# Nineteen products of a cleared buffer ahead of the first data, and two steps moved ahead in the memory's key stage

## The chip, the core and the metric

The kernel runs on one core of a Trainium2 chip. The core has a matrix engine, TensorE (PE), whose weights are loaded by a queue of its own (PEld), and VectorE (DVE), ScalarE (ACT) and GpSimd (POOL); SyncE (SP) issues most of the DMA transfers. Each engine runs its own instructions strictly in order, and they wait for each other by semaphores. The metric is the device time of one execution in microseconds (us), the median of several.

## What is computed

One layer of a hybrid encoder trunk, for two request groups with shared weights (1024 and 512 tokens, model width 1024, a memory of 256 tokens for each group). The change lies in the first stage, the keys and values of the memory for the cross-attention; the rest follows it on the same engines.

```python
def rmsnorm(x, g):
    xf = x.astype(jnp.float32)
    r = lax.rsqrt(jnp.mean(xf * xf, axis=-1, keepdims=True) + EPS)
    return (xf * r * g.astype(jnp.float32)).astype(x.dtype)

def memory_cross_attention(hn, mem, norm_mem_g, w_q, w_kv, w_xo):
    mn = rmsnorm(mem, norm_mem_g)
    k, v = jnp.split(mn @ w_kv, 2, axis=-1)
    ...

def trunk(x, mem, ...):
    xn = rmsnorm(h, norm_mix_g[l])
    h = h + hybrid_mixer(xn, w_in[l], ...)
    h = h + memory_cross_attention(rmsnorm(h, ...), mem, ...)
    h = h + swiglu(rmsnorm(h, ...), w_gate_up[l], w_down[l])
    return rmsnorm(h, norm_final_g)
```

## The kernel before

Every dense product is made of three: each float32 operand is split into a rounded high part and a rest, and `product` (lines 859 to 861) issues weight rest by data high, weight high by data rest, weight high by data high, each 128x128 by up to 512 columns, accumulated in one PSUM bank.

**Weights.** They come in slots of 128x1024 (512 KB) that alternate between two halves. SP loads slot n into half n % 2 of `WR` (`weights`, line 401) once the slot two earlier has been split. On ACT `hi(m, q)` (lines 1340 to 1347) waits for that load and for the number q of finished results on PE (`res`), since it overwrites a half of `WHI` that PE has read; it copies `WR` to `WHI`. On DVE `lo(m)` (line 1841) waits for that and writes the rest to `WLO`, which frees `WR` for the next load and lets PE use the slot.

**The memory's stage.** `MEM` is loaded in four transfers. ACT and DVE split its eight row tiles, times the norm's gain, into `MN`; PE multiplies each of 16 weight slots by `MN`. Slots 0 to 7 are the keys: `key(n)` (24 products of 512 columns) into bank n % 4, so that key(4) and later ones wait until DVE has emptied the bank (`evac`). `key_out(n)` (line 1943) multiplies the bank by the norm's factor `RM` into one of two halves of `KVS`, which SP stores to scratch memory (line 441); key_out(n) waits for the store of key_out(n - 2). Slots 8 to 15 are the values: `value(half, j)`, four parts of six products each, into banks 0 to 3 and 4 to 7; the four parts of value(0, 0) wait for key_out(4) to key_out(7).

**The norm's factor.** ACT squares `MEM` (`mem_square`, line 1368), DVE adds the squares up in `MACC` (`mem_sum`, line 1934). PE sums over partitions (lines 994 and 996, "the memory's sums"); ACT takes the root (`root`, line 1356), which needs another table of functions; DVE refines it by Newton's step (lines 1831 to 1854) and only then runs key_out(0).

**In between.** ACT and DVE also prepare the tokens' eight tiles (`x_tile`, lines 1340, 1376, 1960 and 1966), and DVE computes some parameters of the state-space branch (`parameters`, lines 1871 to 1882). On SP, tiles 2 and 3 of the tokens are loaded into the room of `MEM`, so that their loads wait for all eight squares; the loads of the weight slots 4 and 5 stand behind them in the queue. A store of `KVS` stands behind the load of a later slot there.

The order of all this is written by hand: the order of the statements in the functions of each engine is the order of its instructions.

Of the kernel before, what the change touches and what calls it, by code (L numbers as in the profile page):

```python
# [18 lines left out]
F32 = mybir.dt.float32  # L19
F32R = mybir.dt.float32r  # L20
# [5 lines left out]
P = 128  # L26
D = 1024
KT = D // P
T_PROMPT, T_SAMPLE = 1024, 512
T = T_PROMPT + T_SAMPLE  # L30
BLK = 512
NB = T // BLK
NMEM = 256
M2 = 2 * NMEM
# [82 lines left out]
def build(nc, io, scratch):  # L117
# [42 lines left out]
    def at(name, kb, shape, dt=F32):  # L160

        assert w0 + kb * K + 4 * math.prod(shape) <= nc.sbuf_usable_end, name
        return nc.alloc_sbuf_tensor_at(name, [P] + shape, dt, offset=w0 + int(kb * K))
# [8 lines left out]
    MSQ = at("MSQ", 80, [2, M2])  # L172
    KVS = at("KVS", 32, [2, M2])
    VVH, VVL = at("VVH", 78, [4, M2], F32R), at("VVL", 48, [4, M2], F32R)
    RM = at("RM", 84, [M2])
    NT0 = at("NT0", 86, [BLK])
    PA = at("PA", 88, [16, GD])

# [90 lines left out]
    PS = [nc.alloc_psum_tensor(f"bank{i}", [P, BLK], F32) for i in range(8)]  # L269
# [3 lines left out]
    def S(name):  # L273
        if name not in sem:
            sem[name] = nc.alloc_semaphore(name)
        return sem[name]
# [24 lines left out]
    def blk(b):  # L301
        return slice(b * BLK, (b + 1) * BLK)
# [5 lines left out]
    def key_bank(n):  # L308

        return PS[n % 4]  # L310
# [544 lines left out]
    def _(pe):  # L855
        def product(out, w, x, first, last, onto=False):

            pe_mm = nc.tensor.matmul
            pe_mm(out, w[1], x[0], start=first, stop=False, skip_group_check=onto)  # L859
            pe_mm(out, w[0], x[1], start=False, stop=False, skip_group_check=onto)  # L860
            return pe_mm(out, w[0], x[0], start=False, stop=last, skip_group_check=onto)  # L861

        def wts(par, c):

            return WHI[:, par, c * P:(c + 1) * P], WLO[:, par, c * P:(c + 1) * P]
# [99 lines left out]
        def key(n):  # L965

            pe.wait_ge(wlo, n + 1)
            if n >= 4:
                pe.wait_ge(evac, n - 3)
            for k in range(KT):  # L970
                if n == 0:
                    pe.wait_ge(S("mem_lo"), k + 1)
                last = product(key_bank(n)[:], wts(n % 2, k), (MN[:, 0, k, :], MN[:, 1, k, :]), k == 0, k == KT - 1)
            last.then_inc(res, 1)

        def value(half, j):
# [10 lines left out]
                                   (WHI[:, par, cols], WLO[:, par, cols]), k == 0, k == KT - 1)  # L987
            last.then_inc(res, 1)

        key(0)  # L990
        key(1)
        pe.wait_ge(S("consts_in"), 7 * 16)
        pe.wait_ge(S("mem_acc"), KT)
        nc.tensor.matmul(PS[6][:], ones[:], MACC[:], start=True, stop=True).then_inc(S("mem_sums"), 1)
        for m in range(M2 // P):
            last = nc.tensor.matmul(PS[7][:, m:m + 1], MACC[:, m * P:(m + 1) * P], ones[:, 0:1],
                                    start=True, stop=True)
        last.then_inc(S("mem_sums"), 1)
        for n in range(2, KT):
            key(n)  # L1000
        for j in range(4):
            value(0, j)
# [77 lines left out]
        for q in range(GROUPS // QUAD):  # L1080
            pe.wait_ge(s5b_in(q), 96 if q > 1 else 48)
            for g in range(QUAD):
# [7 lines left out]
                for d in (1, 0):  # L1090
                    last = nc.tensor.matmul((out[:, ::-1] if d else out).rearrange("p (s t) -> p s t", t=2),  # L1091
                                            WO[q][:, g, d, :], H[:, :, d * GROUPS + QUAD * q + g, :],
                                            start=False, stop=d == 0)
# [217 lines left out]
        for g in range(2):  # L1311
            n, s, d = G_ENTRIES * g, G_STEPS * g, CHUNKS * g
# [25 lines left out]
    def _(act):  # L1338
        def copy(out, in_, scale=1.0):
            return nc.scalar.activation(out, in_, ACT.Copy, scale=scale)  # L1340

        def hi(m, q, i=0, each=0, di=1):

            par = m % 2
            act.wait_ge(raw[par], 16 * (m // 2 + 1) + 16 * di * i)
            act.wait_ge(res, q + each * i)
            copy(WHI[:, par, :], WR[:, par, :]).then_inc(whi, 1)
# [6 lines left out]
        def root(out, in_):  # L1354

            return nc.scalar.activation(out, in_, ACT.Abs_reciprocal_sqrt, scale=1.0 / D, bias=epsc[:, 0:1])
# [7 lines left out]
        def mem_square(k):  # L1364

            if k >= 2:
                act.wait_ge(S("mem_acc"), k - 1)
            nc.scalar.activation(MSQ[:, k % 2, :], MEM[:, k, :], ACT.Square).then_inc(S("mem_sq"), 1)
# [22 lines left out]
        for k in range(4, KT):  # L1391
            mem_square(k)
        hi(3, 2)
        act.wait_ge(S("consts_in"), 7 * 16)
        act.wait_ge(S("mem_sums"), 1)
        root(RM[:], PS[6][:]).then_inc(S("mem_root"), 1)
        act.wait_ge(S("mem_sums"), 2)
# [13 lines left out]
        for n in range(3, 2 * KT):  # L1411
            if n == KT + 4:
                values_hi(0)
            hi(n + 1, n)
            if n in X_SLOT:
                x_tile(X_SLOT[n])
            if n == KT + 4:
                act.wait_ge(S("angles"), 2)
                nc.scalar.activation(PA[:, 9, :], PA[:, 9, :], ACT.Sin).then_inc(S("sines"), 1)
                nc.scalar.activation(PA[:, 10, :], PA[:, 10, :], ACT.Sin).then_inc(S("sines"), 1)  # L1420
            if n == KT + 5:
                for b in range(NB):
                    act.wait_ge(S("sums"), b + 1)
                    root(RB[:, blk(b)], PS[b][:]).then_inc(S("root"), 1)
# [11 lines left out]
        with loop(nc.scalar, 2) as i:  # L1436
            for par in range(2):
                act.wait_ge(S(f"kv_stored{par}"), 192 * i)
            for jj in range(2):
                j = 2 * i + jj  # L1440
                for part in range(3):
# [7 lines left out]
                    if part == 2:  # L1449
                        if jj == 1:  # L1450
                            act.wait_ge(S("tables_made"), 32 * i)
                        for b in range(NB):
                            n = NB * jj + b
# [314 lines left out]
        for g in range(2):  # L1768
            n, s, d, r = G_ENTRIES * g, G_STEPS * g, CHUNKS * g, G_RAWS * g
# [50 lines left out]
    def _(dve):  # L1820
        step = Count(S("vector_step"))

        def then(ins):

            step.up(ins)
            dve.wait_ge(step.sem, step.n)

        V = nc.vector
# [8 lines left out]
        def lo(m, di_i=0):  # L1837

            par = m % 2
            dve.wait_ge(whi, m + 1 + di_i)  # L1840
            V.tensor_tensor(WLO[:, par, :], WR[:, par, :], WHI[:, par, :].bitcast(F32), ALU.subtract  # L1841
                            ).then_inc(wlo, 1)
# [95 lines left out]
        def key_out(n):  # L1938

            dve.wait_ge(res, n + 1)  # L1940
            if n >= 2:
                dve.wait_ge(S(f"kv_stored{n % 2}"), 16 * (n // 2))
            V.tensor_tensor(KVS[:, n % 2, :], key_bank(n)[:], RM[:], ALU.mult).then_inc(evac, 1)

# [12 lines left out]
        def x_tile(k):  # L1957
# [9 lines left out]
            else:  # L1967
                V.tensor_copy(ACC[:], SQ[:, 0, :]).then_inc(S("x_acc"), 1)

        lo(0)  # L1970
        dve.wait_ge(S("gains_in"), 16)
        for k in range(KT):
# [8 lines left out]
        for k in range(4, KT):  # L1981
            mem_sum(k)
        lo(3)
        dve.wait_ge(S("mem_root"), 1)
        newton(RM[:], PS[6][:], NT0).then_inc(S("mem_rms"), 1)
        dve.wait_ge(S("mem_rms"), 1)
# [5 lines left out]
        for n in range(3, 2 * KT):  # L1992
            if n == KT + 4:
                values_out(0)
            lo(n + 1)
            if n <= KT:
                key_out(n - 1)
            if n in X_SLOT:
                x_tile(X_SLOT[n])
            if n == 6:  # L2000
                parameters(0)
                parameters(1)
            if n == KT + 3:
                parameters(2)
            if n == KT + 5:
                parameters(3)
                parameters(4)
            if n == 2 * KT - 1:
                parameters(5)
                parameters(6)  # L2010
            if n == KT + 6:
                for b in range(NB):
                    dve.wait_ge(S("root"), b + 1)
                    newton(RB[:, blk(b)], PS[b][:], NT0).then_inc(S("rms"), 1)
                    dve.wait_ge(S("rms"), b + 1)
# [36 lines left out]
        with loop(V, 2) as i:  # L2052
            step.enter(i, 2)
            for jj in range(2):
# [35 lines left out]
                for b in range(NB):  # L2090
                    n = NB * jj + b
# [593 lines left out]
        for g in range(2):  # L2685
            n, s, d, r = G_ENTRIES * g, G_STEPS * g, CHUNKS * g, G_RAWS * g
# [157 lines left out]
```

## Time and profile before

| | us |
|---|---|
| median of 3 runs | 2411.2 (2410.23 to 2412.22) |
| the profiled execution | 2410.73 |
| its span, first to last instruction | 2408.8 |
| PE busy | 2384.1 |
| DVE busy | 1657.3 |
| ACT busy | 746.8 |

The span is the part of the profiled execution that the records cover; 1.9 us lie around it. Times within the profile are counted from its start. An engine that is busy nearly all of the span sets the time; another one matters only where this one waits for it, and a timeline row gives such an idle time and what ended it in brackets.

### The profile page before, as it was taken

What the parts mean: (1) busy time and instruction counts of PE and PEld (TensorE: products, weight loads), DVE (VectorE), ACT (ScalarE), POOL (GpSimd) and SP (SyncE); (2) the same over time, 40 slices, a digit from 0 to 9 for tenths busy, and PEclk for the clock granted to TensorE, in tenths of its full rate; (3) what the DMA queues carried; (4) which work ended last, traced back from release to release, by engine and by line L of the source; (5) the groups of instructions that cost most, each with busy time, mean ns of one, the idle gap of its engine ahead of it and who ended that gap; (6) DMA issues with size and microseconds to landing.
All of it is one profiled execution on the core that took longest, in us unless ns stands there. A gap on an engine that the chain in (4) does not pass through costs nothing.

```text
span 2408.8 us, 33626 instructions
## 1 busy us (share of the span) xinstructions
PE 2384.1 (99%) x12204; PEld 2168.1 (90%) x12204; DVE 1657.3 (69%) x3026; ACT 746.8 (31%) x1253; POOL 261.6 (11%) x263
## 2 busy tenths in 40 slices
PE   8999999999999999999999999999999999999998
PEld 7788888888889888888889999999999999999997
DVE  7735564578875982451563787888788787777776
ACT  6401111222323321220342254433333333333333
POOL 0068880000000210000000000001001000000000
PEclk9999999999999999999999999999999999999999
DMA  7533336632218532232332122223233622222222
GB/s 249 167 117 84 91 81 180 184 112 87 87 69 276 198 134 101 83 108 76 125 94 88 44 70 70 87 100 107 91 104 108 254 70 74 77 72 84 77 77 77
DMA packets 145599, 267.26 MB, mean 111 GB/s; under 512 B 46656, under 2 KB 90176, under 8 KB 145472
## 3 DMA queue, kind: packets, MB, share of 16 engines
q1 hardware_dynamic: 138512, 244.05, 30.9%
q0 software_dynamic: 5664, 18.36, 2.0%
q10 hardware_dynamic: 1296, 3.17, 0.4%
q8 instruction: 79, 1.29, 0.2%
q14 instruction: 48, 0.39, 0.1%
HBM read 200.55 MB, written 67.08 MB: 111 GB/s over the span
## 4 chain that ended last, share of the span: by engine, by line
PE 93%; DVE 3%; ACT 1%; DMA 1%; issue 1%; SPq 0%; DVEq 0%; ACTq 0%
PE bank L859 30%; PE bank L861 30%; PE bank L860 30%; PE bank L1091 1%; ACT PB L1589 1%; DVE PT L1846 1%; DVE PB L2358 1%; PE bank L1048 1%; PE bank L1089 0%; DVE ON L1846 0%; DMA scratch_L<-LL 0%; DVE smx L2350 0%; DMA scratch_KV<-KVS 0%; ACT ON L1340 0%; DMA MEM<-memT 0%
## 5 line engine op out<-in xcount | busy, mean ns | idle before, releaser
L859 PE MATMUL bank<-XN,WLO 128*128 128x512 f32 x1200 | 468.0, 390 | 0.8 <-issue 0.8
L861 PE MATMUL bank<-XN,WHI 128*128 128x512 f32 x1200 | 466.9, 389 | 0.0
L860 PE MATMUL bank<-XN,WHI 128*128 128x512 f32 x1200 | 466.8, 389 | 0.0
L859 PE MATMUL bank<-XH,EL 128*128 128x384 f32 x1232 | 412.1, 334 | 0.0
L860 PE MATMUL bank<-XL,EH 128*128 128x384 f32 x1232 | 411.5, 334 | 0.0
L861 PE MATMUL bank<-XH,EH 128*128 128x384 f32 x1232 | 411.5, 334 | 0.0
L859 PEld LDWEIGHTS bank<-XN,WLO 128*128 128x128 f32 x1200 | 225.3, 188 | 47.8 <-issue 1.6
L860 PEld LDWEIGHTS bank<-XN,WHI 128*128 128x128 f32 x1200 | 225.3, 188 | 47.5 <-issue 0.5
L861 PEld LDWEIGHTS bank<-XN,WHI 128*128 128x128 f32 x1200 | 225.3, 188 | 46.8
L859 PE MATMUL bank<-AF,EL 128*128 128x384 f32 (+2 forms) x704 | 236.7, 336 | 0.5 <-DVE HR L2512 0.3
L861 PE MATMUL bank<-AF,EH 128*128 128x384 f32 (+2 forms) x704 | 235.6, 335 | 0.0
L860 PE MATMUL bank<-AF,EH 128*128 128x384 f32 (+2 forms) x704 | 235.5, 335 | 0.0
L859 PEld LDWEIGHTS bank<-XH,EL 128*128 128x128 f32 x1232 | 231.2, 188 | 0.3
L860 PEld LDWEIGHTS bank<-XL,EH 128*128 128x128 f32 x1232 | 231.2, 188 | 0.3
L861 PEld LDWEIGHTS bank<-XH,EH 128*128 128x128 f32 x1232 | 231.2, 188 | 0.0
L1340 ACT ACTIVATE EH<-RAW 128x512 fp32r<-128x512 f32 x219 | 137.9, 630 | 252.3 <-PE bank L861 252.3
L1340 ACT ACTIVATE WHI<-WR 128x1024 fp32r<-128x1024 f32 x92 | 97.1, 1055 | 353.6 <-PE bank L861 334.6
L1340 ACT ACTIVATE EH<-SW 128x512 fp32r<-128x512 f32 x176 | 110.7, 629 | 226.1 <-PE bank L861 170.4
L2512 DVE TENSOR_TENSOR HR<-bank,HR 128x384 f32<-128x384 f32 x304 | 158.6, 556 | 32.0 <-PE bank L861 31.1
L2389 DVE TENSOR_TENSOR EL<-SW,EH 128x512 fp32r<-128x512 f32 x176 | 121.5, 690 | 71.2 <-ACT EH L1340 66.3
L1841 DVE TENSOR_TENSOR WLO<-WR,WHI 128x1024 fp32r<-128x1024 f32 x92 | 121.6, 1322 | 65.1 <-ACT WHI L1340 53.1
L2389 DVE TENSOR_TENSOR EL<-RAW,EH 128x512 fp32r<-128x512 f32 x219 | 150.9, 690 | 21.6 <-ACT EH L1340 14.3
(290 smaller groups left out, 3697.4 us busy)
## 6 DMA issues: line engine op xcount, KB each, us to landing
RAW<-W_all SPq DMA_DIRECT2D x131, 512.0 KB, 3.5
WR<-W_all SPq DMA_DIRECT2D x92, 512.0 KB, 4.5
scratch_G<-GS SPq DMA_DIRECT2D x16, 768.0 KB, 3.7
XS<-xT SPq DMA_DIRECT2D x8, 768.0 KB, 5.8
scratch_CO<-COS SPq DMA_DIRECT2D x8, 768.0 KB, 3.7
COL<-scratch_CO SPq DMA_DIRECT2D x8, 768.0 KB, 4.2
G2L<-scratch_G SPq DMA_DIRECT2D x8, 768.0 KB, 5.7
G1L<-scratch_G SPq DMA_DIRECT2D x8, 768.0 KB, 7.2
```

The lines of the kernel that those rows point to most:

```text
L859: pe_mm(out, w[1], x[0], start=first, stop=False, skip_group_check=onto)
L860: pe_mm(out, w[0], x[1], start=False, stop=False, skip_group_check=onto)
L861: return pe_mm(out, w[0], x[0], start=False, stop=last, skip_group_check=onto)
L1048: last = nc.tensor.matmul(PS[bank0 + h][:, g * NC:(g + 1) * NC], VT[par][:, d, 2 * h + g, :], one(U, 2 * it + g), start=True, stop=True)
L1091: last = nc.tensor.matmul((out[:, ::-1] if d else out).rearrange("p (s t) -> p s t", t=2), WO[q][:, g, d, :], H[:, :, d * GROUPS + QUAD * ...
L1340: return nc.scalar.activation(out, in_, ACT.Copy, scale=scale)
L1589: nc.scalar.activation(PB[:, par, lt, :], PS[2 * par + lt // 2][:, (lt % 2) * NMEM:(lt % 2 + 1) * NMEM], ACT.Exp, scale=SCALE, bias=snm[:, ...
L1841: V.tensor_tensor(WLO[:, par, :], WR[:, par, :], WHI[:, par, :].bitcast(F32), ALU.subtract).then_inc(wlo, 1)
L1846: return V.tensor_tensor(out, full, part.bitcast(F32), ALU.subtract)
L2358: V.tensor_scalar(PB[:, par, lt, :], PB[:, par, lt, :], sri[:, par, lt:lt + 1], None, ALU.mult).then_inc(S("probs"), 1)
L2389: V.tensor_tensor(EL[p][:], src, EH[p][:].bitcast(F32), ALU.subtract).then_inc(S("entry_lo"), 1)
L2512: V.tensor_tensor(h, PS[4 + r][:, 0:HB], h, ALU.add).then_inc(S("down_added"), 1)
```

## The change

- DVE first clears a new tile `ZEROS` (128x512), which shares the room of `RM`. PE, as its first work, waits for that and issues 19 products of `ZEROS` by itself into bank 7, whose results nobody reads.
- On PE key(2) goes ahead of the memory's sums, which stood between key(1) and key(2).
- On ACT hi(4, 3), which waits for slot 4's load and for the end of key(2), goes ahead of the two roots; on DVE lo(4) goes ahead of Newton's steps. The loops that had them leave them out.

```diff
--- before.py
+++ after.py
@@ -172,7 +172,7 @@
     MSQ = at("MSQ", 80, [2, M2])
     KVS = at("KVS", 32, [2, M2])
     VVH, VVL = at("VVH", 78, [4, M2], F32R), at("VVL", 48, [4, M2], F32R)
-    RM = at("RM", 84, [M2])
+    RM, ZEROS = at("RM", 84, [M2]), at("ZEROS", 84, [BLK], F32R)
     NT0 = at("NT0", 86, [BLK])
     PA = at("PA", 88, [16, GD])
 
@@ -987,8 +987,12 @@
                                    (WHI[:, par, cols], WLO[:, par, cols]), k == 0, k == KT - 1)
             last.then_inc(res, 1)
 
+        pe.wait_ge(S("vector_step"), 1)
+        for _ in range(19):
+            nc.tensor.matmul(PS[7][:], ZEROS[:, 0:P], ZEROS[:], start=True, stop=True)
         key(0)
         key(1)
+        key(2)
         pe.wait_ge(S("consts_in"), 7 * 16)
         pe.wait_ge(S("mem_acc"), KT)
         nc.tensor.matmul(PS[6][:], ones[:], MACC[:], start=True, stop=True).then_inc(S("mem_sums"), 1)
@@ -996,7 +1000,7 @@
             last = nc.tensor.matmul(PS[7][:, m:m + 1], MACC[:, m * P:(m + 1) * P], ones[:, 0:1],
                                     start=True, stop=True)
         last.then_inc(S("mem_sums"), 1)
-        for n in range(2, KT):
+        for n in range(3, KT):
             key(n)
         for j in range(4):
             value(0, j)
@@ -1391,6 +1395,7 @@
         for k in range(4, KT):
             mem_square(k)
         hi(3, 2)
+        hi(4, 3)
         act.wait_ge(S("consts_in"), 7 * 16)
         act.wait_ge(S("mem_sums"), 1)
         root(RM[:], PS[6][:]).then_inc(S("mem_root"), 1)
@@ -1411,7 +1416,8 @@
         for n in range(3, 2 * KT):
             if n == KT + 4:
                 values_hi(0)
-            hi(n + 1, n)
+            if n > 3:
+                hi(n + 1, n)
             if n in X_SLOT:
                 x_tile(X_SLOT[n])
             if n == KT + 4:
@@ -1967,6 +1973,7 @@
             else:
                 V.tensor_copy(ACC[:], SQ[:, 0, :]).then_inc(S("x_acc"), 1)
 
+        then(V.memset(ZEROS[:].bitcast(F32), 0.0))
         lo(0)
         dve.wait_ge(S("gains_in"), 16)
         for k in range(KT):
@@ -1981,6 +1988,7 @@
         for k in range(4, KT):
             mem_sum(k)
         lo(3)
+        lo(4)
         dve.wait_ge(S("mem_root"), 1)
         newton(RM[:], PS[6][:], NT0).then_inc(S("mem_rms"), 1)
         dve.wait_ge(S("mem_rms"), 1)
@@ -1992,7 +2000,8 @@
         for n in range(3, 2 * KT):
             if n == KT + 4:
                 values_out(0)
-            lo(n + 1)
+            if n > 3:
+                lo(n + 1)
             if n <= KT:
                 key_out(n - 1)
             if n in X_SLOT:
```

PE, from the last products of key(1) to the first of key(2), the memory's sums (`MACC` by `ones`) between; one piece of the difference:

```order
 L860 MATMUL bank<-MN,WHI 128x512
 L861 MATMUL bank<-MN,WHI 128x512
-L994 MATMUL bank<-MACC,ones 128x512
-L996 MATMUL bank<-ones,MACC 128x1 x4
 L859 MATMUL bank<-MN,WLO 128x512
 L860 MATMUL bank<-MN,WHI 128x512
```

They now follow the 24 products of key(2).

ACT before, from hi(1) to the first tokens' tile; each WHI row is one `hi`:

```order
L1340 ACTIVATE WHI<-WR 128x1024
L1368 ACTIVATE MSQ<-MEM 128x512 x4
L1340 ACTIVATE WHI<-WR 128x1024
L1368 ACTIVATE MSQ<-MEM 128x512 x4
L1340 ACTIVATE WHI<-WR 128x1024
L1356 ACT_TABLE_LOAD
L1356 ACTIVATE RM<-bank,epsc 128x512
L1356 ACTIVATE rcol<-bank,epsc 128x4
L1340 ACTIVATE WHI<-WR 128x1024
```

ACT now:

```order
L1344 ACTIVATE WHI<-WR 128x1024
L1372 ACTIVATE MSQ<-MEM 128x512 x4
L1344 ACTIVATE WHI<-WR 128x1024
L1372 ACTIVATE MSQ<-MEM 128x512 x4
L1344 ACTIVATE WHI<-WR 128x1024 x2
L1360 ACT_TABLE_LOAD
L1360 ACTIVATE RM<-bank,epsc 128x512
L1360 ACTIVATE rcol<-bank,epsc 128x4
L1344 ACTIVATE XN<-XS_72,gains 128x1536
L1380 ACTIVATE SQ<-XS_72 128x1536
```

The fifth hi stood behind the two roots; it stands ahead of the table load that they need.

DVE before, from lo(3) on; the rows of lines 1831 to 1854 are Newton's steps, each KVS row is key_out:

```order
L1841 TENSOR_TENSOR WLO<-WR,WHI 128x1024
L1831 TENSOR_TENSOR NT_84<-RM 128x512
L1852 SCALAR_TENSOR_TENSOR NT_84<-bank,NT_84 128x512
L1834 TENSOR_SCALAR NT_84<-NT_84 128x512
L1854 TENSOR_TENSOR RM<-RM,NT_84 128x512
L1831 TENSOR_TENSOR NT_84<-rcol 128x4
L1852 SCALAR_TENSOR_TENSOR NT_84<-bank,NT_84 128x4
L1834 TENSOR_SCALAR NT_84<-NT_84 128x4
L1854 TENSOR_TENSOR rcol<-rcol,NT_84 128x4
L1943 TENSOR_TENSOR KVS<-bank,RM 128x512 x2
L1841 TENSOR_TENSOR WLO<-WR,WHI 128x1024
L1943 TENSOR_TENSOR KVS<-bank,RM 128x512
```

DVE now:

```order
L1847 TENSOR_TENSOR WLO<-WR,WHI 128x1024 x2
L1837 TENSOR_TENSOR NT_85<-RM 128x512
L1858 SCALAR_TENSOR_TENSOR NT_85<-bank,NT_85 128x512
L1840 TENSOR_SCALAR NT_85<-NT_85 128x512
L1860 TENSOR_TENSOR RM<-RM,NT_85 128x512
L1837 TENSOR_TENSOR NT_85<-rcol 128x4
L1858 SCALAR_TENSOR_TENSOR NT_85<-bank,NT_85 128x4
L1840 TENSOR_SCALAR NT_85<-NT_85 128x4
L1860 TENSOR_TENSOR rcol<-rcol,NT_85 128x4
L1949 TENSOR_TENSOR KVS<-bank,RM 128x512 x3
L1966 SCALAR_TENSOR_TENSOR XN<-XS_72,gains,XN 128x1536
L1974 COPY ACC<-SQ 128x1536
```

lo(4) stood between key_out(1) and key_out(2); it follows lo(3), and three key_out follow one another.

## Rows read from the trace of the kernel before

**Rows 1.** The page: busy time of each engine, share of the span, instructions
```profile
PE 2384.1 (99%) x12204; PEld 2168.1 (90%) x12204; DVE 1657.3 (69%) x3026; ACT 746.8 (31%) x1253; POOL 261.6 (11%) x263
```

**Rows 2.** Timeline of PE: start us, us, engine, line, operation [idle before]
```profile
8.28 0.77 PE L859 MATMUL bank<-MN,WLO 128*128 128x512 f32 x1 [8.28 <-DVE MN L1974]
...
14.39 0.41 PE L861 MATMUL bank<-MN,WHI 128*128 128x512 f32 x1
14.64 0.40 PE L859 MATMUL bank<-MN,WLO 128*128 128x512 f32 x1
...
16.69 0.39 PE L859 MATMUL bank<-MN,WLO 128*128 128x512 f32 x1
...
24.15 0.48 PE L859 MATMUL bank<-MN,WLO 128*128 128x512 f32 x1
```

**Rows 3.** Timeline of all engines, 12 to 25 us, and one of ACT
```profile
12.69 1.23 DVE L1841 TENSOR_TENSOR WLO<-WR,WHI 128x1024 fp32r<-128x1024 f32 x1
...
15.08 0.63 ACT L1368 ACTIVATE MSQ<-MEM 128x512 f32<-128x512 f32 x1 [0.16 <-DVE MACC L1934]
...
16.95 1.06 ACT L1340 ACTIVATE WHI<-WR 128x1024 fp32r<-128x1024 f32 x1 [1.24 <-PE bank L861]
...
21.41 0.80 SPq L412 DMA_DIRECT2D XS<-xT  x2
...
22.38 1.06 ACT L1340 ACTIVATE WHI<-WR 128x1024 fp32r<-128x1024 f32 x1 [1.05 <-PE bank L861]
...
23.58 1.28 ACT L1356 ACT_TABLE_LOAD   x1
23.99 1.06 SPq L401 DMA_DIRECT2D WR<-W_all  x2
...
29.96 1.06 ACT L1340 ACTIVATE WHI<-WR 128x1024 fp32r<-128x1024 f32 x1 [4.24 <-PE bank L861]
```

**Rows 4.** Transfers issued at 0.87, 23.99, 29.75, 55.24: count, KB, us to landing
```profile
WR<-W_all SPq DMA_DIRECT2D x1, 512.0 KB, 3.6
...
WR<-W_all SPq DMA_DIRECT2D x1, 512.0 KB, 5.6
...
scratch_KV<-KVS SPq DMA_DIRECT2D x1, 256.0 KB, 2.7
...
scratch_KV<-KVS SPq DMA_DIRECT2D x1, 256.0 KB, 5.8
```

**Rows 5.** Timeline of DVE, 29 to 62 us
```profile
29.03 1.29 DVE L1943 TENSOR_TENSOR KVS<-bank,RM 128x512 f32<-128x512 f32 x2
31.05 1.23 DVE L1841 TENSOR_TENSOR WLO<-WR,WHI 128x1024 fp32r<-128x1024 f32 x1 [0.73 <-ACT WHI L1340]
32.49 0.69 DVE L1943 TENSOR_TENSOR KVS<-bank,RM 128x512 f32<-128x512 f32 x1 [0.22 <-DMA scratch_KV<-KVS]
...
36.49 1.23 DVE L1841 TENSOR_TENSOR WLO<-WR,WHI 128x1024 fp32r<-128x1024 f32 x1 [0.71 <-ACT WHI L1340]
...
47.37 1.23 DVE L1841 TENSOR_TENSOR WLO<-WR,WHI 128x1024 fp32r<-128x1024 f32 x1 [0.22 <-ACT WHI L1340]
...
53.61 1.23 DVE L1841 TENSOR_TENSOR WLO<-WR,WHI 128x1024 fp32r<-128x1024 f32 x1
...
61.11 0.69 DVE L1943 TENSOR_TENSOR KVS<-bank,RM 128x512 f32<-128x512 f32 x1 [1.14 <-DMA scratch_KV<-KVS]
```

**Rows 6.** Timeline of PE at 61.85 us
```profile
61.85 0.50 PE L859 MATMUL bank<-WHI,MN 128*128 128x512 f32 x1 [0.71 <-DVE KVS L1943]
```

**Rows 7.** Groups by line, DVE: count, busy us, mean ns
```profile
L2637 DVE MEMSET FA<- 128x768 f32 x1 | 0.7, 698 | 0.1
```

**Rows 8.** Timeline of PE at 439.63; busy time by stretch, PEclk the granted clock
```profile
439.63 0.38 PE L1034 MATMUL bank<-WK,BBL 128*16 128x128 f32 x2 [1.78 <-DVE LL L2141]
...
441.00:442.00 1.00, 1.00 (x7) 0.72 (x6) 1.00 (x5) 0.00 (x0) 0.00 (x0) 0.53 1.16 342
...
444.00:445.00 1.00, 1.00 (x6) 1.00 (x6) 0.71 (x4) 0.66 (x3) 0.00 (x0) 0.76 0.73 187
```

## The prediction

> **What bounds the kernel now.** Read first the page's busy times: TensorE (PE) is busy 2384.1 us of a span of 2408.8 [rows 1]. It is the bound, so whatever delays it early is hardly ever won back; all that this change touches lies in the first 67 us, and I read that stretch in order of time. The starts of the matmuls come next [rows 2]: 14 products of one shape take from 8.28 to 14.39, 0.436 us each, and the nine from 14.64 to 16.69 take 0.228 each. 512 columns in 0.436 us is 1.17 GHz, the lower of the clock's two levels (1.2 and 2.4 GHz); 0.228 us is the upper one with a little loss. PE had done nothing before 8.28. So 14 products of key(0) cost 14 x 0.208 = 2.9 us too much. Third, the chain of ScalarE (ACT), VectorE (DVE) and the loads in the same stretch [rows 3], and how long its transfers take to land [rows 4]. Last, DVE from 31 to 62 us [rows 5] and what PE does beside it [rows 6]: DVE is idle for 0.2 to 0.7 us at a time, so it has next to nothing to give, and at 61.85 PE waits for it already.
>
> **The zero products.** The memset of 512 columns costs 0.70 x 512/768 = 0.47 us by the nearest row [rows 7]; DVE has no other work before 5.6 us, so it costs nothing. When PE reaches its first instruction no row shows; SyncE's and ACT's first instructions stand near 0.9 us, so I estimate PE's start at 1.5 us. If the clock rises after the same 6.11 us of products as before [rows 2], 14 products in 6.1 us and 5 at 0.228 end near 8.75, 0.45 us after the first data. key(0) then takes 24 x 0.228 = 5.46 us and ends near 14.2. Its successor could not start much sooner: the second weight slot is split at 12.69 + 1.23 = 13.92 [rows 3]. key(1) began at 16.69 before, so PE is 2.5 us ahead here.
>
> This is where a rule of the skill speaks for the change. The rows show the half-speed start [rows 2]. The Trainium skill (TensorE: Matmul & The Clock Gate, "Part 1: The HAM clock gate") says that the throttled clock is the default and that activity releases it; this trace agrees. If the rule alone decided, the time would fall by that 2.5 us, which is rival E below, with a price worked out from the rows.
>
> **What the 2.5 us are worth to the loads.** hi(2) (the third slot's copy) waited for key(0) until 16.95; the ACT work ahead of it ends at 15.08 + 0.63 = 15.71 [rows 3]. So it starts 1.24 us sooner, not 2.5. lo(2), the last four squares and sums, and with them the wait on SyncE's queue that lets the x tiles overwrite MEM, all follow by 1.24. The x loads go at 21.41 - 1.24 = 20.17. Behind them in the queue come the three parameter loads and then the load of the fifth slot, at 23.99 - 1.24 = 22.75. It takes 5.6 us to land [rows 4], behind the 1.5 MB of the x tiles: 28.35. Before it landed at 29.59 and hi(4) started at 29.96, after key(2), whose end was the later of the two. That load's lateness cost nothing then.
>
> **hi(4) ahead of the roots: the step that decides.** PE finishes key(2) near 14.2 + 2 x 5.46 = 25.1, so hi(4)'s other condition comes long before 28.35. But ACT works in order. Until the load has landed, the table load and the two roots are queued behind hi(4), and behind them Newton's steps on DVE, key_out(0) and so the emptying of bank 0 for key(4). In the trace the hi that stood directly ahead of the roots started at 22.38, and key_out(0) at 29.03 [rows 3], 6.65 us later. Now that hi starts at 28.4: key_out(0) at 35.05, 6.0 us later than before. It ends at 35.73 and key(4) starts at 35.8, where it started at 24.15 + 2 x 5.48 = 35.1 [rows 2]. PE is done with key(2) at 25.1; the sums took no more than 2.0 us (key(1) ended near 16.69 + 5.46 = 22.15, key(2) began at 24.15 [rows 2]), so key(3) ends near 32.6. PE then waits 3.2 us, and its lead has become 0.7 us of delay.
>
> A rule speaks against this order too. Between the end of that hi (23.44) and the table load at 23.58 there is 0.14 us, and the load itself is 1.28 us [rows 3]. The Trainium skill (ScalarE: Activation LUTs, "What ACT_TABLE_LOAD costs") adds a drain of 1.38 us to each switch of tables; by it the roots would come up to 1.4 us later still and the time be near 2418.7. The trace shows no such gap, so it is taken as nothing.
>
> **lo(4) ahead, and what it uncovers.** DVE ran lo(4) at 31.05 [rows 5], while the store of key_out(0) landed (2.7 us [rows 4]). Now lo(4) is done before the roots, DVE goes from key_out(1) straight to key_out(2), which reuses the first half of KVS, and waits for that store: 35.75 + 2.7 = 38.45, key_out(2) at 38.5 where it was 32.49, again 6.0 later. From there DVE's work is one row behind another. Before it had idle of 0.71 ahead of lo(5) and 0.22 ahead of each of lo(6) and lo(7) [rows 5]; 1.15 us in all, and that is all that it can make good. lo(5) comes at 36.49 + 6.0 - 0.71 = 41.8 and is done at 43.0, so key(5) waits another 1.8 us after key(4)'s end at 41.25. lo(7) comes at 47.37 + 6.0 - 1.15 = 52.2, 4.85 late. Between it and key_out(7) there is no slack of DVE's own: lo(7), key_out(5), the first parameters, lo(8), then the weight load that waits for lo(8) and the store queued behind it on SyncE, whose landing (5.8 us [rows 4]) key_out(7) awaits, idle for 1.14. So key_out(7) moves from 61.11 to 65.96, and the product of the value stage that waits for it from 61.85 to 66.7 [rows 5, 6]. PE gets there from key(5) at 43.05 with three keys (16.4), a short wait for lo(8) (done at 59.7) and three quarters of a value tile (4.1), at 63.8: it waits 2.9 where the row says 0.71. After that place DVE and ACT are led by PE again, and the delay of 4.85 us goes through to the end. On its own that is 2410.73 + 4.85 = 2415.6 for the profiled execution, which lay 0.5 under the median.
>
> **The clock after the new stall.** No row shows a 2.9 us wait. The nearest is the one of 1.78 us at 439.63, followed by a granted clock of 0.53 from 441 to 442 and of 0.76 from 444 to 445, with two rows of 0.50 between [rows 8]: the sum of what is missing, 0.47 + 0.50 + 0.50 + 0.24, is 1.7 us. The 0.71 wait at 61.85 was followed by none. Ends: nothing, or a stretch like the 6.11 us of the start, 2.9. I take 1.7, by the row of 1.78. A fall after the waits before key(4) and key(5) would be hidden, since PE then waits less later. **The sum: 2410.73 + 4.85 + 1.7 = 2417.3 us.**
>
> **The rivals.**
> A, the forecast: chance 0.45.
> B, the clock holds through the wait: 2415.6, chance 0.25. For it: 0.71 us did no harm; against it: the row of 1.78.
> C, transfers land sooner. A weight load issued into idle queues took 3.6 us, 2.0 less [rows 4]; key_out(7)'s store may land sooner too, worth at most DVE's idle of 1.14. Together 4.85 - 3.1 leaves 2412.5, with one of the two about 2413.6. Against it: the x tiles stand ahead of the load as before. Chance 0.12.
> D, the zero products don't do what they should (PE starts late, or the clock does not rise before the data). Then hi(2) keeps its 16.95, everything above is 1.24 later: 2416.8 without, 2418.5 with the drop. Chance 0.08.
> E, faster: the lead reaches the end. Its place is hi(4)'s start; it needs key_out(0) out of the way by key(3)'s end at 32.6, so hi(4) no later than about 25, the load landed 2.3 us after its issue; and DVE's lag must vanish before key_out(7). No load in the rows lands that fast. It gives 2410.73 - 2.5 = 2408.2. Chance 0.10.
>
> **How the numbers follow.** The likeliest is A, 2417.3. The range takes in C's lower end and, above, the forecast with D's 1.24 and the longest drop less what is already in the sum (1.2): 2412.5 to 2419.7. It leaves out E. Some 0.2% (4.8 us) is what a measurement of this kernel can tell from no change, so slower means above 2416.0. A and D lie there, and a third of B, whose 2415.6 is on the line: 0.45 + 0.08 + 0.08 = 0.61. Within: the rest of B, C and nearly all of E, 0.37. Faster by over 4.8 us: 0.02, since even E saves half of it.
>
> **What will show it.** Right: matmuls 0.23 us apart from key(0) on; hi(2) near 15.7; hi(4) released by the landing of its load near 28.4 and not by PE; the table load near 29.5; key_out(0) near 35; PE waits for KVS before key(4), for WLO before key(5), and 2 to 3 us for KVS near 66.7; DVE without idle from 38.5 to 62; a granted clock of 0.5 somewhere from 66 to 70. Wrong: hi(4) released by PE near 25, or a first wait of PE that is shorter than 1 us at key(4), would leave E; DVE idle between lo(5) and lo(8) would mean that the lag is made good; a loss that arises after 110 us is not mine.

## The result, and the profile of the changed kernel

| | before | changed |
|---|---|---|
| median of 12 runs | 2411.14 us (2409.03 to 2412.95) | 2415.86 us (2414.89 to 2417.05) |
| the profiled execution | 2410.73 | 2416.88 |
| its span | 2408.8 | 2414.3 |

The ratio is 1.002, with a 95% interval of 1.0012 to 1.0027: the change makes the kernel slower by 4.7 us. The forecast was 2417.3 in a range of 2412.5 to 2419.7.

The timeline of all engines at the start, first the memset on DVE, then PE's rows, which answer to [rows 2] (start us, us, engine, line, operation, count, [idle before]):

```profile
1.04 0.48 DVE L1976 MEMSET ZEROS<- 128x512 f32 x1 [1.04 <-PEq L2839]
...
1.58 6.20 PE L992 MATMUL bank<-ZEROS 128*128 128x512 f32 x19 [1.58 <-DVE ZEROS L1976]
...
8.36 0.47 PE L859 MATMUL bank<-MN,WLO 128*128 128x512 f32 x1 [0.58 <-DVE MN L1981]
```

The 19 products run from 1.58 to 7.78, and the clock is up before the data: the next start after 8.36 is at 8.67 and from there on one every 0.23 us, where before 14 products took 0.436 each. key(1) begins at 14.04 (16.69 before).

ACT's timeline of the changed kernel, which answers to [rows 3]:

```profile
15.70 1.04 ACT L1344 ACTIVATE WHI<-WR 128x1024 fp32r<-128x1024 f32 x1
...
19.97 1.05 ACT L1344 ACTIVATE WHI<-WR 128x1024 fp32r<-128x1024 f32 x1
28.98 1.06 ACT L1344 ACTIVATE WHI<-WR 128x1024 fp32r<-128x1024 f32 x1 [7.97 <-DMA WR<-W_all]
30.06 1.28 ACT L1360 ACT_TABLE_LOAD   x1
```

The load that the third of these rows waits for, in SyncE's timeline, and its landing (count, KB, us), as in [rows 3, 4]:

```profile
22.78 0.91 SPq L401 DMA_DIRECT2D WR<-W_all  x2
...
WR<-W_all SPq DMA_DIRECT2D x1, 512.0 KB, 6.2
```

hi(2) starts at 15.70 and hi(3) at 19.97 without a wait. hi(4), the third row, waits 7.97 us, and not for PE: for its load, issued at 22.78 and landed 6.2 us later at 28.98. The table load stands right behind it, and the root behind that. That order is the change's.

DVE's timeline, which answers to [rows 5] (each KVS row is key_out, the first of them two; each WLO row is a lo):

```profile
30.07 1.23 DVE L1847 TENSOR_TENSOR WLO<-WR,WHI 128x1024 fp32r<-128x1024 f32 x1 [7.80 <-ACT WHI L1344]
...
35.50 1.29 DVE L1949 TENSOR_TENSOR KVS<-bank,RM 128x512 f32<-128x512 f32 x2
38.53 0.69 DVE L1949 TENSOR_TENSOR KVS<-bank,RM 128x512 f32<-128x512 f32 x1 [1.73 <-DMA scratch_KV<-KVS]
...
41.73 1.22 DVE L1847 TENSOR_TENSOR WLO<-WR,WHI 128x1024 fp32r<-128x1024 f32 x1
...
51.99 1.22 DVE L1847 TENSOR_TENSOR WLO<-WR,WHI 128x1024 fp32r<-128x1024 f32 x1
54.21 0.69 DVE L1949 TENSOR_TENSOR KVS<-bank,RM 128x512 f32<-128x512 f32 x1 [0.99 <-DMA scratch_KV<-KVS]
...
65.58 0.68 DVE L1949 TENSOR_TENSOR KVS<-bank,RM 128x512 f32<-128x512 f32 x1
```

lo(4) waits 7.80 us for hi(4), key_out(0) comes at 35.50 instead of 29.03, key_out(2) waits 1.73 us for the store of key_out(0), and from 38.53 to key_out(7) at 65.58 DVE is idle for 0.99 us alone, at key_out(5). Before, that same stretch (32.49 to 61.11) had 2.3 us of idle in it, 1.15 ahead of lo(5) to lo(7) and 1.14 ahead of key_out(7).

PE's timeline: its two waits, which answer to [rows 6], and the first product of the stage after the memory's:

```profile
36.34 0.76 PE L859 MATMUL bank<-MN,WLO 128*128 128x512 f32 x1 [3.90 <-DVE KVS L1949]
...
66.32 0.50 PE L859 MATMUL bank<-WHI,MN 128*128 128x512 f32 x1 [0.95 <-DVE KVS L1949]
...
109.91 0.47 PE L859 MATMUL bank<-XN,WLO 128*128 128x512 f32 x1 [0.76 <-issue]
```

The kernel before, PE's timeline at that same product:

```profile
105.43 0.47 PE L859 MATMUL bank<-XN,WLO 128*128 128x512 f32 x1 [0.76 <-issue]
```

PE waits 3.90 us at key(4) and 0.95 at the product that needs key_out(7). PE enters the next stage at 109.91 instead of 105.43, 4.48 us late. That is the loss of the change, and it is complete by then. The two spans differ by 5.5 us: the other 1.0 arises later (see the last section). Another 0.65 us of the 6.15 between the two profiled executions lies outside the spans.

The busy time by stretch, PE's first, with the granted clock in the third column from the end:

```profile
36.00:38.00 2.00, 1.66 (x4) 1.40 (x5) 0.79 (x2) 2.00 (x2) 0.00 (x0) 0.50 0.83 166
...
42.00:44.00 2.00, 2.00 (x9) 1.62 (x8) 2.00 (x3) 0.00 (x0) 0.00 (x0) 0.87 0.09 10
```

After the wait of 3.90 us the granted clock is at 0.5 until past 42 us: the first 14 of key(4)'s 24 products run at half pace, one every 0.43 us. From 43 us on it is 1.00 again, and after the wait at 66.32 it stays there.

### The profile page after: what moved, and what is told of

Read it like the earlier page. It is cut to its first block, busy times and chain, and to the rows that moved or that the text cites. A ratio compares the mean times of both kernels' runs of the same rounds, so it can differ in the third digit from the quotient of the medians.

```text
span 2414.3 us, 33666 instructions
## 1 busy us (share of the span) xinstructions
PE 2390.6 (99%) x12223; PEld 2172.4 (90%) x12223; DVE 1658.2 (69%) x3027; ACT 746.4 (31%) x1253; POOL 263.4 (11%) x263
## 3 DMA queue, kind: packets, MB, share of 16 engines
q8 instruction: 79, 1.29, 0.2%
## 4 chain that ended last, share of the span: by engine, by line
PE 91%; DVE 4%; ACT 1%; DMA 1%; issue 1%; SPq 0%; DVEq 0%; ACTq 0%
PE bank L859 30%; PE bank L861 30%; PE bank L860 30%; PE bank L1095 1%; ACT PB L1595 1%; DVE PT L1852 1%; DVE PB L2367 1%; DMA scratch_L<-LL 0%; PE bank L1093 0%; DVE ON L1852 0%; PE bank L1052 0%; DMA scratch_KV<-KVS 0%; DVE smx L2359 0%; DMA WR<-W_all 0%; ACT ON L1344 0%
```

## The experiments

Two theories were put to the test. The queue theory: hi(4) holds the roots until its load has landed, and DVE carries the lag to key_out(7). Against it: the zero products or key(2)'s place cost by themselves, or PE's clock in key(4) is the loss. The kernel before was run again beside each four kernels, with a median of 2411.37 us in the first four and 2411.1 in the others. The medians are of 11 runs each (moves_alone: 8). Beside them I give PE's entry into the next stage, the row that read 105.43 before and 109.91 after the change, since an execution's later stages add differences of their own. An entry comes from one execution, whose own time stands in the last column: for zeros_alone, zeros_key2, lo4_back and tile_first it was the fastest of the 11, by 0.9 to 2.1 us below the median, and for the change it lay 1.0 above. How much the entry varies between executions of one kernel was not measured, so small differences of it prove nothing.

| kernel | us, median | ratio to before, 95% | PE's entry, us | that execution, us |
|---|---|---|---|---|
| before | 2411.14 | | 105.43 | 2410.73 |
| the change | 2415.86 | 1.0012 to 1.0027 | 109.91 | 2416.88 |
| zeros_alone | 2410.04 | 0.9986 to 1.0004 | 102.93 | 2409.12 |
| zeros_key2 | 2411.66 | 0.9994 to 1.0012 | 105.07 | 2410.25 |
| moves_alone | 2418.08 | 1.0014 to 1.0035 | 111.45 | 2418.62 |
| clock_kept | 2416.93 | 1.0014 to 1.0032 | 109.44 | 2416.38 |
| load4_early | 2412.68 | 0.9997 to 1.0015 | 105.73 | 2412.65 |
| lo4_back | 2416.92 | 1.0016 to 1.0034 | 109.50 | 2415.62 |
| tile_first | 2414.31 | 1.0006 to 1.0024 | 107.64 | 2412.19 |
| squares_first | 2408.45 | 0.9979 to 0.9997 | 102.05 | 2408.58 |

### The zero products alone

The edit against the kernel before; the buffer and its memset, as in the change, are left out here:

```diff
+        pe.wait_ge(S("vector_step"), 1)
+        for _ in range(19):
+            nc.tensor.matmul(PS[7][:], ZEROS[:, 0:P], ZEROS[:], start=True, stop=True)
         key(0)
         key(1)
```

> The kernel before with the 19 zero products alone; key(2), hi(4) and lo(4) stay where they were. Queue theory (the loss of the change comes from hi(4) standing ahead of the roots until its load lands, and from DVE's lag behind it): there is no loss here. key(0) runs 0.23 us a product, hi(2) starts at 15.7 instead of 16.95, squares, sums, roots and key_out follow 1.24 us sooner, PE's wait for key_out(7) comes at about 60.6, and the time is 1.2 us below the kernel before: 2409.9. Rival, the zero products themselves cost (they hold the first data back, or bring no clock): 2411.1 or more. Rival, the lead of 2.5 us reaches the end: 2408.6.

2410.04 us, and PE enters the next stage 2.5 us sooner. The timelines of PE and, below it, of ACT:

```profile
20.91 1.10 PE L997 MATMUL bank<-MACC,ones 128*128 128x512 f32 x2 [1.28 <-DVE MACC L1937]
...
28.79 1.06 ACT L1343 ACTIVATE WHI<-WR 128x1024 fp32r<-128x1024 f32 x1 [4.56 <-DMA WR<-W_all]
```

PE waits 1.28 us for the sums of squares. hi(4) waits for its load here too, but nothing urgent stands behind it. The zero products do not cost: a loss of over 0.04%, 1 us, lies outside the interval. How much they gain stays open, as the interval includes 1. The median fits the 1.2 us of the queue theory; the entry fits the 2.5 us of the second rival, since key(2) starts 1.5 us sooner (22.66) and PE's wait for key_out(7) is gone in this profile.

### The zero products and key(2)

The edit against the kernel with the zero products alone:

```diff
         key(0)
         key(1)
+        key(2)
         ...
-        for n in range(2, KT):
+        for n in range(3, KT):
```

> The zero products and key(2) ahead of the sums; hi(4) and lo(4) stay behind the roots. Queue theory: the roots are free to run at the end of the sums near 26.8, key_out(0) ends near 31, key(4) starts near 32.7, two us ahead of the kernel before; the load of slot 4 is waited for by hi(4) alone, with nothing urgent behind it. key_out(2) comes near 33.6 (32.5 before), DVE makes the 1.15 us good by lo(7), so key_out(7) is where it was and PE waits there for 2.5 to 2.9 us: 2411.1, or 2410.0 if the store ahead of key_out(7) lands sooner, or up to 1.7 more if the clock falls in that wait. Rival, key(2)'s place is the loss: near 2415.

2411.66 us, entry at 105.07: the time is near the 2411.1 that was expected, and nothing like 2415. The roots run ahead of hi(4), as the timeline of ACT shows; below it two rows of PE's:

```profile
26.20 1.28 ACT L1360 ACT_TABLE_LOAD   x1 [5.21 <-PE bank L998]
...
29.13 1.06 ACT L1344 ACTIVATE WHI<-WR 128x1024 fp32r<-128x1024 f32 x1 [0.80 <-DMA WR<-W_all]
...
34.12 0.50 PE L859 MATMUL bank<-MN,WLO 128*128 128x512 f32 x1 [1.64 <-DVE WLO L1845]
...
61.46 0.50 PE L859 MATMUL bank<-WHI,MN 128*128 128x512 f32 x1 [1.18 <-DVE KVS L1947]
```

The table load starts at 26.20, where the changed kernel has it at 30.06. The waits were forecast elsewhere: key(4) starts at 34.12 and not near 32.7, since lo(4) comes behind key_out(1). PE waits 1.64 us for it there and 1.18 for key_out(7), at 61.46 (61.85 before), where 2.5 to 2.9 were expected. The lead of PE ends in waits for DVE. By the entries of these profiles key(2)'s place costs 2.1 us against the zero products alone (102.93), and the place of hi(4) and lo(4) the other 4.8.

### The moves alone

The edit against the changed kernel; the buffer and its memset go too:

```diff
-        pe.wait_ge(S("vector_step"), 1)
-        for _ in range(19):
-            nc.tensor.matmul(PS[7][:], ZEROS[:, 0:P], ZEROS[:], start=True, stop=True)
         key(0)
         key(1)
         key(2)
```

> The change without the zero products and the memset; both moves stay. Queue theory: hi(2) waits for key(0) again (16.95), the x loads and slot 4's load go 1.24 us later, it lands 1.24 later, and the whole chain behind hi(4) with it: 1.2 us above the changed kernel, 2417.1. Rival, the zero products cost something of their own: near or below 2415.9. Rival, what is lost is PE's own time (its clock and its lead, not DVE's chain): PE is 2.5 us later from the start, 2418.4.

2418.08 us, between the 2417.1 of the queue theory and the 2418.4 of the last rival, and nearer to the rival. Its trace does not bear out the way to that number: in this execution the clock rose by itself after eight slow products, hi(2) started at 15.86, and the load landed at 28.30, no later than in the changed kernel. What its trace does show is the term that the changed kernel lacked, in PE's timeline and the busy time by stretch behind the second of the waits (granted clock third from the end):

```profile
35.67 0.47 PE L859 MATMUL bank<-MN,WLO 128*128 128x512 f32 x1 [1.80 <-DVE KVS L1946]
...
66.26 0.65 PE L859 MATMUL bank<-WHI,MN 128*128 128x512 f32 x1 [2.84 <-DVE KVS L1946]
...
66.00:67.00 1.00, 0.74 (x2) 0.64 (x3) 1.00 (x2) 0.00 (x0) 0.00 (x0) 0.73 0.59 174
67.00:68.00 1.00, 1.00 (x4) 0.71 (x4) 1.00 (x2) 0.00 (x0) 0.00 (x0) 0.50 0.99 399
...
70.00:71.00 1.00, 1.00 (x6) 0.82 (x5) 0.77 (x1) 1.00 (x2) 0.00 (x0) 1.00 0.27 111
```

After 1.80 us at key(4) the clock held, PE came to the value stage on time, waited 2.84 us for key_out(7), and the clock fell to 0.5. From that product to the next stage it took 111.45 - 66.26 = 45.19 us, against 105.43 - 61.85 = 43.58 before: 1.6 us. The same trace speaks against the last rival: key(1) began at 15.60, 1.6 us later than in the change, yet PE starts the product that waits for key_out(7) at 66.26, where the change has 66.32. PE's later start does not reach that place. The interval of its ratio overlaps that of the change.

### The clock kept up

```diff
         for n in range(3, KT):
             key(n)
+            for _ in range(16 if n == 3 else 0):
+                nc.tensor.matmul(PS[5][:], MN[:, 0, 0, 0:P], MN[:, 0, 0, :], start=True, stop=True)
```

> The changed kernel with 16 products of memory data into an unused bank between key(3) and key(4), 3.6 us at full pace, so that PE has work in its 3.9 us wait and the granted clock does not fall to 0.5 from 36 to 42 us. The kernel's output is the same. Queue theory: DVE's chain from key_out(2) to key_out(7) sets the time, key(4) at half pace was hidden under it, and PE only waits longer for key_out(7) at 66.3: 2415.9, or up to 1.7 more if the clock falls there instead. Clock theory (the loss is the 24 products of key(4) at 0.43 instead of 0.23 us): 2411 to 2413.

2416.93 us, entry at 109.44, 0.5 us sooner than with the change; the median is 1.1 above it, and the two intervals of the ratio overlap. The wait at key(4) is all but filled and the clock stays, as PE's timeline and one stretch of key(4) show:

```profile
36.17 0.47 PE L859 MATMUL bank<-MN,WLO 128*128 128x512 f32 x1 [0.29 <-DVE KVS L1951]
...
42.79 0.50 PE L859 MATMUL bank<-MN,WLO 128*128 128x512 f32 x1 [0.90 <-DVE WLO L1849]
...
60.13 0.50 PE L859 MATMUL bank<-WHI,MN 128*128 128x512 f32 x1 [0.73 <-DVE WLO L1849]
...
65.87 0.50 PE L859 MATMUL bank<-WHI,MN 128*128 128x512 f32 x1 [1.35 <-DVE KVS L1951]
...
38.00:40.00 2.00, 2.00 (x11) 1.64 (x10) 1.69 (x2) 0.65 (x1) 0.00 (x0) 1.00 0.62 223
```

PE waits instead for lo(5), lo(8) and key_out(7); with the 0.29 left at key(4) that is 0.29 + 0.90 + 0.73 + 1.35 = 3.3 us. The half-speed stretch of key(4) was hidden under DVE's chain; the clock theory's 2411 to 2413 did not come. (That theory priced all 24 products of key(4); only 14 were slow, worth 2.9 us, which would give 2413.)

### Slot 4's load earlier

```diff
         weights(3, 1)
+        weights(4, 0)
         sp.wait_ge(S("mem_lo"), KT)
         ...
-            weights(n + 2, n % 2)
+            if n > 2:
+                weights(n + 2, n % 2)
```

> The changed kernel with one load moved on SyncE's queue: slot 4's weights go straight behind slot 3's, ahead of the wait for the squares and of the x tiles. Queue theory: it lands near 22, hi(4) is released by the end of key(2) near 25.1 instead of the load at 28.98, the table load starts near 26.3, key_out(0) ends near 32.4, key(4) starts near 32.6 with hardly a wait, DVE's lag of 2.6 at key_out(2) shrinks by 1.15 to 1.5 at lo(7): 2411.5 to 2412.6, three to four us below the changed kernel. Rival, the load is not what holds hi(4) or DVE lags for another reason: near 2415.9. Rival, with the load early the lead of PE reaches the end: 2408.6.

2412.68 us, entry at 105.73: by the entry 4.2 us of the 4.5 are back, by the medians 3.2 of the 4.7, and the interval of the ratio includes 1. The timeline of ACT at hi(4), and of PE at two of its waits:

```profile
25.24 1.06 ACT L1346 ACTIVATE WHI<-WR 128x1024 fp32r<-128x1024 f32 x1 [4.34 <-PE bank L863]
...
32.59 0.47 PE L861 MATMUL bank<-MN,WLO 128*128 128x512 f32 x1 [0.24 <-DVE KVS L1951]
...
62.13 0.50 PE L861 MATMUL bank<-WHI,MN 128*128 128x512 f32 x1 [1.31 <-DVE KVS L1951]
```

hi(4) now waits for PE and starts at 25.24; key(4) starts at 32.59 with a wait of 0.24. This settles what held the roots. And in its trace stands the second half of the mechanism: with PE 2.5 us ahead at key(4), it is 0.3 behind the kernel before at key_out(7), 62.13. The lead of PE does not reach the end even with the load there.

### lo(4) back behind key_out(1)

```diff
         lo(3)
-        lo(4)
         ...
-            if n > 3:
-                lo(n + 1)
+            lo(n + 1)
```

> The changed kernel with lo(4) back between key_out(1) and key_out(2); hi(4) stays ahead of the roots. Theory of the prediction, that the move of lo(4) uncovers the store of key_out(0): lo(4) now fills the 1.73 us that DVE waits for it, so key_out(2) starts at 38.5 as in the changed kernel; ahead of Newton's steps lo(4) filled a wait too. DVE's chain is the same and so is the time, 2415.9 within 0.5; key(4) starts some 1.5 us later for its weights, which is hidden. Rival, lo(4)'s place costs by itself: the time falls by 1.2 or more, 2414.7 or below. Rival, PE's start of key(4) decides: 2417.4.

2416.92 us, 1.1 above the change, where it should have been within 0.5; entry at 109.50, 0.4 sooner. DVE's timeline:

```profile
36.54 1.21 DVE L1847 TENSOR_TENSOR WLO<-WR,WHI 128x1024 fp32r<-128x1024 f32 x1
38.11 0.69 DVE L1949 TENSOR_TENSOR KVS<-bank,RM 128x512 f32<-128x512 f32 x1 [0.36 <-DMA scratch_KV<-KVS]
...
41.32 1.22 DVE L1847 TENSOR_TENSOR WLO<-WR,WHI 128x1024 fp32r<-128x1024 f32 x1
```

lo(4) runs in the wait for the store: key_out(2) still starts at 38.11, after 0.36 us more of idle, and lo(5) at 41.32 (41.73 in the change). lo(4)'s place moves PE's start of key(4) to 37.81, after 5.60 us of waiting, and that is hidden. So in this trace lo(4)'s place is neutral for the memory's stage. The first rival is out. The median alone would fit the second, 2417.4, better than the theory; the entry, no later though key(4) started 1.5 us later, speaks against it. Where the median's 1.1 us come from stays open; the two intervals overlap.

### DVE's part of the first x tile ahead of key_out(2)

```diff
+            if n == 3:
+                x_tile(0)
             if n <= KT:
                 key_out(n - 1)
-            if n in X_SLOT:
+            if n in X_SLOT and n > 3:
                 x_tile(X_SLOT[n])
```

> The changed kernel with the DVE part of the first x tile ahead of key_out(2), so that DVE works while the store of key_out(0) lands. Queue theory (DVE's chain sets the time): lo(5) comes about 1.6 us sooner, near 40.1 instead of 41.73, so does everything down to key_out(7), and the time falls by 1.0 to 1.7 to 2414.2 to 2414.9 (less where the later store waits take some of it). Rival, PE's half pace in key(4) or the load sets the time: no change, 2415.9.

2414.31 us, as the queue theory has it: lo(5) at 40.00 instead of 41.73, entry at 107.64. In DVE's timeline the wait for the store is gone; the stretch below it, that the clock still fell:

```profile
39.40 0.69 DVE L1949 TENSOR_TENSOR KVS<-bank,RM 128x512 f32<-128x512 f32 x1
40.00 1.22 DVE L1847 TENSOR_TENSOR WLO<-WR,WHI 128x1024 fp32r<-128x1024 f32 x1
...
63.30 0.69 DVE L1949 TENSOR_TENSOR KVS<-bank,RM 128x512 f32<-128x512 f32 x1
...
38.00:40.00 2.00, 2.00 (x6) 1.51 (x6) 2.00 (x4) 0.90 (x1) 0.00 (x0) 0.50 0.62 201
```

Only DVE's order was changed, and key_out(7) came 2.3 us sooner: the waits of 1.73 and 0.99 us are gone, and one of 0.34, at key_out(3), is new. The medians differ by 1.6. So DVE's chain sets the time of the changed kernel. PE itself is close behind: here only 8 products of key(4) were slow, and PE came to the product that needs key_out(7) at 64.04, just as key_out(7) ended. With 14 slow ones it would have come some 1.2 us later (an estimate, 6 x 0.2), and that much of the gain would be gone.

### Squares and sums first: a version that keeps the lead

```diff
-        for k in range(4):
+        for k in range(KT):
             mem_square(k)
         hi(2, 1)
-        for k in range(4, KT):
-            mem_square(k)
         hi(3, 2)
```

The same is done on DVE (all eight sums ahead of lo(2)), and the zero products are added; everything else is as before.

> A version made to keep the lead: the kernel before with the zero products, and on ACT all eight squares ahead of hi(2), on DVE all eight sums ahead of lo(2). Queue theory: the sums of squares are done near 19.8 instead of 22.3, the x loads and slot 4's load go near 19.2 instead of 21.4, PE runs the sums right behind key(1) near 19.9 and key(2) near 21.7 (24.15 before), and everything down to key_out(7) is 2.2 to 2.5 us sooner: 2408.6 to 2409.0. Rival, hi(2) behind the squares makes key(2) wait for its weights: lo(2) done later than 21.7, a gain of 1 us or less, 2410 or more.

2408.45 us, below both kernels, ratio 0.9979 to 0.9997; entry at 102.05, 3.4 us sooner. PE's timeline:

```profile
20.03 1.10 PE L997 MATMUL bank<-MACC,ones 128*128 128x512 f32 x2 [0.23 <-DVE MACC L1935]
...
21.78 0.48 PE L859 MATMUL bank<-MN,WLO 128*128 128x512 f32 x1
```

It waits 0.23 us for the sums and starts key(2) at 21.78 instead of 24.15. With the squares done sooner, the x tiles' loads go at 19.05 instead of 21.41, and the lead reaches ACT and DVE too. The rival is out: key(2) did not wait for lo(2), and the gain is 2.7 us by the medians.

## Why the prediction was right, point by point

**The zero products.** 0.48 us of memset against 0.47, PE's first product at 1.58 against 1.5, key(1) at 14.04 against 14.2. The 19 products were done at 7.78 and not at 8.75, but in the seven other profiles that have them at 7.62 to 8.90, so the estimate was fair and nothing hung on it. The Trainium skill (TensorE: Matmul & The Clock Gate, "Part 1: The HAM clock gate") held: activity released the throttle. Products of zeros counted as such: the first product of data was followed by the next after 0.31 us, where it took 0.56 before. Rival D is out.

**The worth of 2.5 us to the loads.** hi(2) at 15.70 (15.71), x loads at 20.15 (20.17), slot 4's load at 22.78 (22.75). The load took 6.2 us and not 5.6, so it landed at 28.98 instead of 28.35. The issue of the two loads, slot 4's and slot 5's, took 1.06 us before [rows 3], since the second waited for lo(3), and takes 0.91 now. In all seven profiles in which that issue took 0.91 to 0.94 the load landed after 6.2 to 6.4 us; where it took 1.06 (before) and 1.08 (moves_alone), after 5.6 and 5.4. That the closer neighbour is the reason was not tested.

**hi(4) ahead of the roots.** Shown: hi(4) released by the load, key_out(0) at 35.50 (35.05), key(4) at 36.34 (35.8); and undone in load4_early, where only the load was moved. The Trainium skill's drain (ScalarE: Activation LUTs, "What ACT_TABLE_LOAD costs") did not show: hi(4) ends at 30.04, the load starts at 30.06 and the root 1.29 us later. The measurement decides, and leaving it out was right.

**lo(4) and DVE's lag.** key_out(2) at 38.53 (38.5), lo(5) at 41.73 (41.8), lo(7) at 51.99 (52.2): within 0.2 us. That key_out(2) fits so well is luck: the load landed 0.6 us later than forecast, and the store of key_out(0) in 2.2 us instead of 2.7. "What it uncovers" was too strong: lo4_back shows that DVE would have reached key_out(2) no sooner with lo(4) in the gap. The delay comes from key_out(0)'s lateness, the gap is only how it looks. Two store waits came out otherwise: key_out(5) waited 0.99 us, and key_out(7)'s 1.14 was gone, since its store, whose load neighbour landed in 3.9, took 4.2 us and not 5.8. key_out(7) at 65.58 (65.96), PE at 66.32 (66.7): 4.47 late against 4.85. In all DVE made good 1.6 us of its 6.0 and not 1.15. The opening's "0.2 to 0.7 us at a time" leaves out the 1.14 of [rows 5], which the prediction counts further on.

**Signs that did not come.** PE did not wait before key(5): its slow start of key(4) filled that wait. The granted clock of 0.5 stood at 36 to 42 us and not at 66 to 70. DVE was idle between lo(5) and lo(8), 0.99 us, which by the prediction's own word would mean that the lag is made good; it was a store wait, and the lag stayed.

**The clock after the stall: the term that was mis-sized.** 1.7 us were put down for PE's wait at key_out(7), and it was 0: PE waited 0.95 us there, not 2.9, and the clock held. The clock had fallen before, at key(4). The prediction allowed for that and said that PE then waits less later; but it did not carry this on to key_out(7), where it kept the wait of 2.9 us and its price. moves_alone, in which the clock held at key(4), shows the wait (2.84 us) and the fall, at 1.6 us. So the size was right for a wait that the changed kernel did not have.

The row behind the price was weaker than it looked, too: the wait of 1.78 us at the same place of the state-space stage was followed by a fall in four of the ten profiles and by none in six (last section).

Of the forecast's 6.55 us the 4.85 are what was measured (4.48 by the entry, 4.7 by the medians). Rival B's time, 2415.6, is nearer to the median than A's, but B's condition, a wait of 2.9 us in which the clock holds, did not come up in the changed kernel, and in moves_alone it did not hold. That the profiled execution, at 2416.88, came within 0.4 of the forecast is luck: 1.0 us of later difference and 0.65 outside the span stand where the 1.7 should have been. The median lies 0.14 below the mark of 2416.0 that the prediction set for slower; the interval of the ratio is finer than that mark, and 1 lies outside it.

**The rivals.** C's parts came in opposite senses: the load later by 0.6, the store ahead of key_out(7) sooner. E needs more than the load: load4_early gave it the load, and 0.3 us of delay were left by the entry (1.6 by the medians).

## What to carry to other kernels

On an engine that works in order, a step that waits for a transfer must not stand ahead of a short step on which other engines wait: look up when the transfer lands, not only when the step's other input is ready. A lead of the busiest engine is worth what the engines behind it can follow; here DVE could make good 1.6 us of a lag of 6.0. The version that leaves the roots free and passes the lead on to the loads and to DVE (squares first) kept it, 2.7 us by the medians; for the zero products alone only the entry shows it. Where a first wait delays the arrival at a second, the clock fall behind the first included, the second shrinks by as much: price it with what is left of it.

## What the runs showed that was not expected

The clock's first rise differs from execution to execution: 14 slow products in the profile of before [rows 2], eight in that of moves_alone (8.44 to 11.93). The start of moves_alone is that of the kernel before, so that kernel too may lose less at its start in some runs; whether this is why its runs spread over 3.9 us was not tested.

The stage of the state-space branch, between one clearing on DVE and the next, is not the same from profile to profile, though neither change nor experiment touches it. DVE's timeline of the changed kernel at both clearings:

```profile
438.36 0.30 DVE L2135 MEMSET H<- 128x64 f32 x2
...
908.90 1.34 DVE L2301 MEMSET ACC<- 128x1536 f32 x1 [0.39 <-ACT WHI L1344]
```

and of tile_first:

```profile
436.09 0.30 DVE L2137 MEMSET H<- 128x64 f32 x2
...
904.99 1.34 DVE L2303 MEMSET ACC<- 128x1536 f32 x1 [0.39 <-ACT WHI L1344]
```

That is 470.54 us and 468.90; over the ten profiles it runs from 468.9 to 471.6, and 469.5 in that of before. So a single execution tells kernels apart only beyond 1 to 2 us, which is why the entries above are read beside medians. Most of the spread is PE's own waiting there, largely for DVE's `LL` rows: 2.0 us before, 3.2 in the changed kernel, 5.3 in moves_alone. Without these waits, and without the 1.7 us of full clock that are missing where it fell, 465.5 to 467.0 us are left over the ten profiles. Why DVE is later in some was not tested.

The clock's fall in this stage is a surprise too, since the prediction's price rests on this place. PE's timeline and a stretch behind the wait (granted clock third from the end), in the changed kernel:

```profile
444.13 0.38 PE L1038 MATMUL bank<-WK,BBL 128*16 128x128 f32 x2 [1.81 <-DVE LL L2150]
...
446.00:447.00 1.00, 1.00 (x6) 0.59 (x4) 0.76 (x5) 0.00 (x0) 0.00 (x0) 0.50 1.15 347
```

and in moves_alone:

```profile
445.61 0.38 PE L1035 MATMUL bank<-WK,BBL 128*16 128x128 f32 x2 [1.77 <-DVE LL L2146]
...
447.00:448.00 1.00, 1.00 (x9) 0.66 (x7) 1.00 (x5) 0.00 (x0) 0.00 (x0) 1.00 1.14 332
```

After the same wait (1.77 to 1.86 us in all ten) the clock fell before, in the changed kernel, in clock_kept and in zeros_key2, and held in the other six. The stage took 470.2 us on average with the fall and 470.5 without: here too PE waited less behind a fall, and the 1.7 us did not show in the time. A fall need not even have the same length: 14 slow products followed the wait of 3.90 us in the changed kernel, 8 that of 3.98 in tile_first, 7 that of 5.60 in lo4_back.
